# A ring of four for the mixer's normalised tokens, and later issue of query weights and conversion pieces

### Which function is being tuned?

```python
xn = rms_norm(h_p, norm_mix_w)                       # mixer
q, k, v, u, gv = mixer_inputs(xn, pos, w_in, ...)
attn = sink_attention(q, k_band, v_band, sinks, mask)      # window of 128
gm = spatial_gate(u, gv_chunks, w_spatial, b_spatial)
h_p = h_p + merge_heads(attn, gm, out_norm_w, w_out)
h_p = h_p + peer(rms_norm(h_p, norm_ffn_w), w_query, sub_keys, expert_u, expert_v)

def peer_tokens(xn, w_query, sub_keys, expert_u, expert_v):     # 16384 experts, top 16 of 8 heads
    q = (xn @ w_query).reshape(n, 8, 2, 128)
    s = einsum('nhpc,hpkc->nhpk', q, sub_keys)
    ...                                              # top 16 of both halves, of their sums, softmax g
    act = gelu(einsum('nhkd,nd->nhk', expert_u[expert], xn))
    return einsum('nhk,nhkd->nd', g * act, expert_v[expert])
# the same for the 16 sample rows, whose keys and values are a cache of 127 rows and their own
```

### Which lines change?

Ring of four, later issue.

`XTt` gets two more buffers, which lie in the halves of `KSj`; that tile is used by the sample item alone, so its load now waits for the last stores from these buffers. The stores count on four semaphores. Conversion pieces 0 and 1 are no longer issued ahead of the first item: item i issues pieces 2i-2 and 2i-1, and item 16 issues the last two. The query weights go with pieces 8 to 11 (items 5 and 6), and `skT_b` with piece 12.

```diff
-        XTt = [sbt(es, f"XTt{i}", [128, 8, 128], BF16) for i in range(2)]
         KSj = sbt(es, "KSj", [128, NS, 128], F32)
+        XTt = [sbt(es, f"XTt{i}", [128, 8, 128], BF16) for i in range(2)] + [KSj[:, 4 * i:4 * i + 4, :].bitcast(BF16).rearrange("p a b -> p (a b)").rearrange("p (c t) -> p c t", t=128) for i in range(2)]
...
                 sp.wait_ge(s["XT"], body_items(i))
-                sp.dma_start(out=XTd[i - 1][:, :, 0:rows(i)], in_=XTt[i % 2][:, :, 0:rows(i)]).then_inc(s[f"x_st{i % 2}"], 16)
+                sp.dma_start(out=XTd[i - 1][:, :, 0:rows(i)], in_=XTt[i % 4][:, :, 0:rows(i)]).then_inc(s[f"x_st{i % 4}"], 16)
...
                     sp.wait_ge(s["ks_st2"], 32)
+                    sp.wait_ge(s["x_st2"], 16 * (NT // 4))
+                    sp.wait_ge(s["x_st3"], 16 * (NT // 4))
                     sp.dma_start(out=KSj[:, :, :], in_=nk_s.rearrange("b j c -> j b c")).then_inc(s["kv_ld"], 16)
...
-                if k < 4:
-                    pool.dma_start(out=wq_b[:, :, k * 512:(k + 1) * 512], in_=g["wq_d"][:, :, k * 512:(k + 1) * 512]).then_inc(rw["wq"], 16)
-                if k == 4:
+                if 8 <= k < 12:
+                    q = k - 8
+                    pool.dma_start(out=wq_b[:, :, q * 512:(q + 1) * 512], in_=g["wq_d"][:, :, q * 512:(q + 1) * 512]).then_inc(rw["wq"], 16)
+                if k == 12:
                     pool.dma_start(out=skT_b[:, :, :], in_=g["skT_d"]).then_inc(rw["skT"], 16)
...
-                if i < NT:
-                    convert(2 * i)
-                    convert(2 * i + 1)
-                yield
-
-            convert(0)
-            convert(1)
+                if i <= NT:
+                    convert(2 * i - 2)
+                    convert(2 * i - 1)
+                yield
+
...
-                if i >= 3:
-                    v.wait_ge(s[f"x_st{sl}"], 16 * ((i - 1) // 2))
-                v.tensor_tensor(out=XTt[sl][:, :, 0:Pn], in0=T1[:, :].rearrange("p (c t) -> p c t", c=8)[:, :, 0:Pn],
+                if i >= 5:
+                    v.wait_ge(s[f"x_st{i % 4}"], 16 * ((i - 1) // 4))
+                v.tensor_tensor(out=XTt[i % 4][:, :, 0:Pn], in0=T1[:, :].rearrange("p (c t) -> p c t", c=8)[:, :, 0:Pn],
```

More of the change, by code:

```diff
@@ L219, in phase_mixer @@
         s = Sems(nc, es, [
-            "consts", "mk_ld", "half", "rs", "win0", "win1", "win2", "win3", "wout", "in_ld0", "in_ld1", "in_ld2", "in_ld3", "y_st0", "y_st1", "x_st0", "x_st1",
+            "consts", "mk_ld", "half", "rs", "win0", "win1", "win2", "win3", "wout", "in_ld0", "in_ld1", "in_ld2", "in_ld3", "y_st0", "y_st1", "x_st0", "x_st1", "x_st2", "x_st3",
             "nkp_st", "ks_st", "ks_st2", "kv_ld", "ngv_st",
@@ L281, in sync_program @@
             store_x(NT + 1)
-            sp.wait_ge(s["x_st0"], 16 * (NT // 2))
-            sp.wait_ge(s["x_st1"], 16 * (NT // 2 + 1))
+            for k in range(4):
+                sp.wait_ge(s[f"x_st{k}"], 16 * (NT // 4 + (1 if k == 1 else 0)))
             sp.wait_ge(s["nkp_st"], 32)
```

### Where does the old version spend its time?

How to read it: one execution, slowest core, us unless ns; L and a number is a source line. 1 busy time by engine, 2 the same in 40 slices (tenths; PEclk the granted TensorE clock), 3 DMA queues, 4 the chain that set the end, 5 groups by cost and what they waited for, 6 DMA issues and landing times.

```text
span 3316.6 us, 59800 instructions; the slowest of 8 cores (3279.5 to 3316.6 us)
## 1 busy us (share of the span) xinstructions
PE 2554.2 (77%) x17011; PEld 1427.7 (43%) x17296; DVE 1781.9 (54%) x6151; ACT 933.2 (28%) x1976; POOL 479.5 (14%) x277
## 2 busy tenths in 40 slices
PE   2442452454305699999999999999999999999986
PEld 1221221222303465555555555555555555554432
DVE  3432442444395676666666666666666666621111
ACT  1221221222203333333333333333333333321110
POOL 2211221221000210210201202202202202100000
PEclk8665665666656899999999999999999999999995
DMA  9996899697304897777767767667667777677698
GB/s 163 134 127 112 114 127 123 97 128 127 90 23 130 257 268 217 222 210 225 223 200 240 218 204 237 212 210 235 207 216 229 211 217 228 201 208 210 193 281 276
DMA packets 296185, 625.98 MB, mean 189 GB/s; under 512 B 37296, under 2 KB 54480, under 8 KB 293792
## 3 DMA queue, kind: packets, MB, share of 16 engines
q1 hardware_dynamic: 282784, 544.45, 54.4%
q0 software_dynamic: 13088, 77.70, 19.5%
HBM read 674.20 MB, written 94.70 MB: 232 GB/s over the span
## 4 chain that ended last, share of the span: by engine, by line
PE 60%; DMA 6%; issue 2%; DVE 1%; ACT 1%; SPq 0%; DVEq 0%; ACTq 0%
PE p_A L1190 26%; PE p_Oa L1201 26%; DMA s_c_UTb<-UTs 4%; PE p_Sd L1146 4%; PE p_Sd L1158 3%; DMA s_c_xq<-XTd 1%; DMA s_c_wqs<-wqd 1%; ACT s_c_WT L1222 1%; PE p_Sd L1161 0%; DVE s_c_Ab L1280 0%; DVE s_c_Ab L1277 0%; DVE s_c_hb L1467 0%; SPq L1114 0%; PE p_Sd L1169 0%; ACT s_c_Gs L1261 0%
## 5 line engine op out<-in xcount | busy, mean ns | idle before, releaser
L1190 PE MATMUL p_A<-s_c_XTr,s_c_UTb 128*128 128x384 bf16 (+4 forms) x6520 | 1055.1, 304 | 54.6 <-DMA s_c_UTb<-UTs 51.9
L1201 PE MATMUL p_Oa<-s_c_Vb,s_c_HT 128*128 128x512 bf16 (+1 forms) x4084 | 1047.5, 385 | 15.6 <-DVE s_c_HT L1298 1.5
L1190 PEld LDWEIGHTS p_A<-s_c_XTr,s_c_UTb 128*128 128x128 bf16 x6520 | 575.8, 99 | 475.7 <-issue 143.7
L1298 DVE TENSOR_TENSOR s_c_HT<-s_c_Gs,s_c_WT 128x128 bf16<-128x128 bf16 (+3 forms) x1499 | 314.3, 247 | 858.8 <-ACT s_c_Gs L1261 848.9
L1261 ACT ACTIVATE s_c_Gs<-p_A 128x384 bf16<-128x384 f32 (+4 forms) x815 | 363.6, 446 | 1164.1 <-PE p_A L1190 1162.1
L1201 PEld LDWEIGHTS p_Oa<-s_c_Vb,s_c_HT 128*128 128x128 bf16 (+1 forms) x4352 | 397.7, 97 | 389.3 <-issue 38.4
L1137 POOL TENSOR_TENSOR s_c_Gf<-s_c_euler,s_c_Gf 128x128 f32<-128x128 f32 (+1 forms) x15 | 314.5, 20967 | 1604.7 <-DVE s_c_sh L1383 1604.7
L1222 ACT CAST s_c_WT<-p_Sd 128x512 bf16<-128x512 f32 x516 | 300.9, 583 | 272.1 <-PE p_Sd L1146 271.8
L1146 PE MATMUL p_Sd<-s_c_Ab,s_c_Bb 128*128 128x128 bf16 x2064 | 206.6, 225 | 58.8 <-ACT s_c_WT L1222 30.3
L352 PE MATMUL p_T<-s_identb,s_xn_b 128*128 128x128 bf16 (+1 forms) x280 | 34.1, 298 | 274.8 <-DVE s_xn_b L569 181.3
L1146 PEld LDWEIGHTS p_Sd<-s_c_Ab,s_c_Bb 128*128 128x128 bf16 x2064 | 156.2, 100 | 161.7 <-issue 85.5
(11 more groups left out here) (207 smaller groups left out, 1863.4 us busy)
## 6 DMA issues: line engine op xcount, KB each, us to landing
s_c_UTb<-UTs SPq DMA_DIRECT2D x815, 256.0 KB, 3.5
s_c_Vb<-Vs SPq DMA_DIRECT2D x815, 256.0 KB, 3.4
s_c_wqs<-wqd SPq DMA_DIRECT2D x120, 512.0 KB, 5.2
UTs<-UT POOLq DMA_DIRECT2D x32, 1024.0 KB, 30.3
Vs<-Vv POOLq DMA_DIRECT2D x32, 1024.0 KB, 38.2
s_xt<-xp SPq DMA_DIRECT2D x17, 512.0 KB, 16.9
y_p<-s_ht SPq DMA_DIRECT2D x16, 512.0 KB, 8.4
s_c_hb<-y_p SPq DMA_DIRECT2D x16, 512.0 KB, 5.5
```

The source lines that it names most:

```text
L1190: m = pe.matmul(A[:, lo:hi], lhsT=UTb[n % NU][:, dc * 128:(dc + 1) * 128], rhs=XTr[:, dc, lo:hi], start=(dc == 0), stop=(dc == 7))
L1201: m = pe.matmul(Oa[2 * (j % K) + half][0:cv.size[j], :], lhsT=HT[n % 2][:, col:col + cv.size[j]], rhs=Vb[n % NV][:, half * 512:(half + 1) ...
L1298: t = v.tensor_tensor(out=HT[n % 2][:, col:col + m * z].rearrange("p (m t) -> p m t", m=m), in0=Gs[n % 2][:, col:col + m * z].rearrange("p ...
```

### What were the times without the change?

| | |
|---|---|
| times of three runs | 3303.14, 3645.26, 3687.39 us |
| the profiled execution's own time | 3318.1 us |
| its span on the slowest core (core 2) | 3316.6 us, granted TensorE clock 0.873 |
| spans of the 8 cores | 3279.5 to 3316.6 us |
| last `XTt` of the mixer begins | 872.6 us |
| DMA share in 200:250, 250:300, 300:350 us | 1.00, 0.75, 0.52 |
| DMA share in 500:550, 550:600, 600:650 us | 0.97, 0.51, 0.79 |
| PE busy in 200:250, 250:300, 300:350 us | 20.38, 7.29, 24.89 us |
| DVE busy in 900:950 us (routing) | 48.86 us |

### What did the forecast say?

The prediction took the mixer as bound by its own chain of engines, and twice by the token store. Its terms, -89 + 10 + 15 = -64 us against 3,303 us, gave 3,239 us, range 3,200 to 3,300.

### What happened to the run time?

Slower: a run takes 1.0% more time than it did.

The change made the kernel about 1% slower: ratio to before 1.0105, 95% interval 1.0082 to 1.0129 (before 3,303 and 3,311 us, after 3,339 and 3,340 us; the range forecast was 3,200 to 3,300). In the profiles the spans' mean over the 8 cores goes from 3,298.2 to 3,318.2 us (+20.0), and the mean time of the mixer's last write of tokens from 861.4 to 882.4 us (+21.0): all of it arises in the mixer.

What follows compares the result with a forecast made beforehand.

Steps and rivals of the forecast that it cites:

- VectorE's two waits for the store of an item's tokens: In the mixer, VectorE twice waits for the store that held its buffer two items before: 88.9 us in all.
- an undisturbed item: In the mixer, one of 17 successive items would take 42.1 us without the two store waits, instead of 47.7 us.
- -89 us from the ring: In the mixer, stores may be late by two more items, 84 us, so both store waits nearly go: -89 us.
- waits that move to the residual's store: In the mixer, ht stays a ring of two and its store is as slow, so some waits move there: +5 to +15 us.
- the strongest way to the other side: Conversions keep the queue full; y stores and sample loads wait, 89 us return, sample item pays 60: 3,363 us; slower, 0.07.
- issuing the first pieces and the query weights later: At the mixer's start, takes two pieces and query weights, some 66 us of queue time, out of the first wait's backlog.
- the last two conversion pieces: In the sample item, 35 us of conversion beside copy and cache loads; with the aliased buffers' store wait, +15 us together.
- the cache load's new wait for the stores from the two added buffers: In the sample item, a new wait for the aliased buffers' stores; with the last two pieces, +15 us together.

### Why was the prediction wrong?

- **Right: what the waits were and what an item takes without them.** The prediction took VectorE's two waits for the store of an item's tokens, 88.9 us on the slowest core, as what the longer ring would remove, and 42.1 us for an undisturbed item. With the ring of four no core waited for that store (68.8 us on the mean of the cores before, 0 after), and with the ring and only half of the conversions in the mixer its writes of tokens ran from 108.1 to 782.8 us on the mean, 42.2 us an item.
- **Wrong: that a longer ring takes the waits away.** This is the step that failed. The sum had -89 us from the ring and +5 to +15 us for waits that move to the residual's store. It had nothing for the loads of an item's input, and there the wait came back: ScalarE's wait for them rose from 3.0 to 60.7 us on the mean of the cores, and to 54.2 us with the ring alone. At the residual's store it came to 0.8 us. The sign stood in the kernel before, whose DMA view of 225 to 310 us, around the first wait, shows the loads nearly as late as the stores (73.7 us):

```profile
s_xt<-xp SPq DMA_DIRECT2D x1, 512.0 KB, 55.0
...
s_rt<-rtp SPq DMA_DIRECT2D x1, 48.0 KB, 70.9
```

VectorE stopped first there, and these loads cost ScalarE only 3.1 us in all. The prediction did give, as the strongest way to the other side, a queue that stays full so that all 89 us return; but it had them at the residual's stores and the sample item's loads, and its 3,363 us, 1.8% above 3,303, lie within the 2% to which it gave a chance of 0.47. The 0.07 was for more than 2%.
- **Why it came back: the conversions leave the DMA engines almost no gap, and the engines serve the two queues packet by packet.** With the ring of four and half of the conversions moved behind the mixer, the input loads' wait fell from 54.2 to 2.2 us. In that run, beside the 15 pieces issued in one go, a store of 32 KB took 216.3 us to land (2.6 us in the kernel after, without conversions beside it), and in 185 us of this the conversion queue and SyncE's queue moved 912 packets each, of 22 KB and of 33 bytes. The Trainium skill, in "DMA: Bandwidth & Descriptors", section "Queues, rings and completion order", states such a turn: each engine round-robins between its queues and drains a whole packet of one before it switches. By that, 912 against 912, the trace agrees, if a packet that the profile counts is a packet of that page, which no run here shows. In the mixer an undisturbed item needs 576 packets of SyncE's queue, 36 per DMA engine; at the 3.2 us of that stretch they would take, as an estimate, about 115 us if the conversion queue never ran empty, against an item of 42 us. In an undisturbed item (166 to 208 us) its two pieces took 81.5% of the engines' time and SyncE's transfers 11.2%, so some 3 us are left free. What uses up that gap makes loads and stores fall behind, until a buffer runs out, VectorE or ScalarE stops, GpSimd issues no further pieces and the queue drains: in the changed kernel its share falls from 94.1% in 460 to 502 us to 19.3% in 586 to 628, behind ScalarE's longest wait. A longer ring chooses which buffer this is; it doesn't make the gap wider. Half the pieces did: the mixer ended 70 us earlier than with the ring alone. That the turns by packet are what holds the loads in the mixer's own stalls is argued from what followed the mixer in that run and not measured there: in 460 to 502 us the queues moved 218 and 307 packets.
- **Wrong: that issuing the first pieces and the query weights later is a relief.** The prediction saw in them the backlog behind the first wait. With the later issue and the old ring of two, the store's waits stayed (70.6 us on the mean, 68.8 before) and came later. In the changed kernel the weights, now in items 5 and 6, do go with a backlog: the conversions' time to landing grew from 32.5 to 74.7 us and more, and the loads starved when the weights were through. With the weights issued ahead of everything, the loads' wait fell from 60.7 to 39.4 us. But against their old place the later one cost little: with the ring alone, which keeps the old place, the wait was 54.2 us.
- **Wrong in size: the end of the mixer.** The prediction had +15 us for the last two conversion pieces, which now run in the sample item, and for the cache load's new wait for the stores from the two added buffers. The wait for the cached values rose by 27.2 us (9.7 to 36.9), and by 24.8 us with the later issue alone; with these pieces behind the sample item it was 9.2 us. The added buffers cost next to nothing: with the ring alone the wait was 10.3 us.
- **The main cause of the outcome**, 1.05% slower (1.0082 to 1.0129): the ring's gain of 68.8 us came back as 57.7 us at the input loads, since the conversions' pace was unchanged, and the last two pieces, issued one item later, cost the sample item 27.2 us. At the mixer's end, on the mean of the cores, the ring alone gave -8.7 us, the later issue alone +27.1, and both +21.0.
- **Left open:** why the wait of the input loads with the ring alone differs between cores (31.7 to 68.8 us), which of the kernel's own loads or stores uses up the gap first, and why the ratios of the halves, taken where the kernel before took 3,317 to 3,357 us, do not give that of the whole: 0.9923 (0.9885 to 0.9961) for the ring and 1.0055 (1.0011 to 1.0100) for the later issue, against 1.0105.

### What carries over to other kernels?

If a wait for a DMA is ended by a queue that is full nearly all the time, count that queue's time against the stage before lengthening a ring: more buffers move the wait to the next DMA with the shortest slack, here from a store to a load. Read the landing times of all DMAs around the wait, since those that cost nothing yet may be as late as the one that does. Compare the packets of both queues in the stall, not only their bytes: here a store of small packets that took turns with large ones took 216.3 us though it moved 32 KB. Background transfers that are issued later end later; look at what stands on the path at their new end, because moving the last pieces behind the sample item gave back its 27 us and lost as much at the next phase's first load.

### What was not expected of the hardware?

- A store of 32 KB took 216.3 us beside a backlog of conversions, while their queue and the store's moved 912 packets each in 185 us: turns by packet, of 22 KB against 33 bytes.
- A backlog of small packets delayed stores far less than one of large packets. While the query weights were in the conversion queue of the changed kernel its packets were small (1,568 for 4.48 MB, 2.9 KB on the mean), and a store of 512 KB landed in 27.8 us although conversions took 74.7; with large packets again (218 for 4.42 MB, 20 KB each) and conversions at 76.3 us, it took 121.7 us.
